# Hybrid encoder layer on eight cores: setup products made four at a time, weight casts placed earlier, another order in two mixers, last embedding scaled ahead

## The diff under test

- Setup products: the input and output operators were made one power at a time (six operations of 128x256 for each of 8 powers); now four powers share each operation (128x1024), and the two subtractions or additions no longer stand between dependent products. They are made ahead of the table `Etab`, which was made first. The 32 maps `R` were masked one at a time from one PSUM bank each; now four share a bank and one masking operation.
- Casts: GpSimd's casts for the weights start at FFN tile 36 instead of 50; five second-FFN down blocks instead of two are cast by tile 103.
- First and last mixer: the state-space input projection, the chunk transposes and chunk states run before the pooling projection; the pooling sums move from ahead of the scan to the steps of the GELU, on scratch columns of another buffer. ScalarE's side is reordered in the same way, and one of its waits goes.
- Last window: GpSimd multiplies the embedding by its norm's root ahead of the gate, into float32 scratch; VectorE then gates it and adds it to `h`, where GpSimd did the scaling and the addition behind VectorE's gating. The first three gate tiles run interleaved over k as each piece of the norm is ready.

```diff
--- before.py
+++ after.py
@@ -92,10 +92,14 @@
         number_sum(("mix", w))
         rm_nr[("mix", w)] = len(rm_nr) + 1
         hm_nr[("mix", w)] = 8 * len(hm_nr)
-        number(*[("P", w, mt) for mt in range(4)])
+        pooling = [("P", w, mt) for mt in range(4)]
+        if 0 < w < n_win - 1:
+            number(*pooling)
         number(*[("Z", w, s) for s in range(4)])
         number(("U", w, 0), ("U", w, 1))
         number(*[("V", w, q4) for q4 in range(4)])
+        if not 0 < w < n_win - 1:
+            number(*pooling)
 
     def number_x(xw):
         number_sum(("x", xw))
...
@@ -138,7 +142,7 @@
     number_x(0)
     number_x(1)
     number(*[("PT", g) for g in range(32)])
-    number(*[("R", g) for g in range(32)])
+    number(*[("R", g4) for g4 in range(8)])
     number_front(0)
     number_back(0)
     for i in range(LAST - 1):
@@ -172,7 +176,7 @@
         phases.append((f, w, range(n0, len(loads))))
 
     def front_back(w):
-        return {2: [("win_pool", w)], 3: [("win_ssm", w)], 11: [("glu", w)], 15: [("wout0", w)], 17: [("wout1", w)]}
+        return {2: [("win_ssm", w)], 6: [("win_pool", w)], 11: [("glu", w)], 15: [("wout0", w)], 17: [("wout1", w)]}
 
...
@@ -185,7 +189,7 @@
     loads += [("gate0", LAST), ("gate1", LAST)]
     load_nr = {key: n for n, key in enumerate(loads)}
 
-    direct = [key for key in loads[0:19]] + [("win_pool", 0), ("win_ssm", 0)]
+    direct = [key for key in loads[0:19]] + [("win_ssm", 0), ("win_pool", 0)]
...
@@ -246,7 +250,7 @@
         tq1 = R2[:, 0:1024].rearrange("p (c g) -> p c g", g=16)
         tq2 = R2[:, 1024:2048].rearrange("p (c g) -> p c g", g=16)
         hnMf = hnM[:].rearrange("p a b -> p (a b)").bitcast(F32)
-        tA, tB = (R1[:, a:a + 528].rearrange("p (s c) -> p s c", s=8) for a in (0, 528))
+        t_mid, t_end = ([R[:, a:a + 528].rearrange("p (s c) -> p s c", s=8) for a in (0, 528)] for R in (R1, R2))
...
         sqM = hnM
         xr = yT[:].rearrange("p a b -> p (a b)").bitcast(F32).rearrange("p (a l) -> p a l", a=4)
+        eL = [a[:, m % 4 * 512:m % 4 * 512 + 512] for a in (R1[:, 2048:4096], R2[:]) for m in range(4)]
         Er, Ei = Etab[:, 0, :, :], Etab[:, 1, :, :]
...
@@ -276,7 +281,7 @@
         plf = pooled[:].rearrange("p a b -> p (a b)").bitcast(F32)
         s5b = plf[:, 0:512].rearrange("p (a g c) -> p a g c", a=2, g=16)
         s5c = plf[:, 512:1024].rearrange("p (a g c) -> p a g c", a=2, g=16)
-        gtmp = Uf[:, 0:128]
+        gtmp = Uf[:, 0:512].rearrange("p (g x) -> p g x", g=4)
         are, aim, ldt = s5a[:, 0, :], s5a[:, 1, :], s5a[:, 2, :]
...
@@ -537,6 +543,7 @@
             def ssm_in(w, s):
                 if s == 0:
                     pe.wait_ge(*loaded(("win_ssm", w)))
+                    pe.wait_ge(hnM_ready, hm_nr[("mix", w)] + 8)
                 key = ("Z", w, s)
                 begin(key)
                 for k in range(8):
@@ -625,14 +632,17 @@
                 yield
 
                 pe.wait_ge(pro_dve, 5)
-                for g in range(32):
-                    gp = g % 16
-                    hs = slice((g // 16) * 64, (g // 16) * 64 + 64)
-                    key = ("R", g)
+                for g4 in range(8):
+                    key = ("R", g4)
                     begin(key)
-                    pe.matmul(bank(key)[:, 0:128], lhsT=Pr[hs, gp, :], rhs=Qr[hs, gp, :], start=True, stop=False)
-                    pe.matmul(bank(key)[:, 0:128], lhsT=Pi[hs, gp, :], rhs=Qni[hs, gp, :], start=False, stop=True).then_inc(m_full, 1)
-                    if g % 6 == 5:
+                    for g in range(4 * g4, 4 * g4 + 4):
+                        gp = g % 16
+                        hs = slice((g // 16) * 64, (g // 16) * 64 + 64)
+                        o = bank(key)[:, (g % 4) * 128:(g % 4 + 1) * 128]
+                        pe.matmul(o, lhsT=Pr[hs, gp, :], rhs=Qr[hs, gp, :], start=True, stop=False)
+                        ins = pe.matmul(o, lhsT=Pi[hs, gp, :], rhs=Qni[hs, gp, :], start=False, stop=True)
+                    ins.then_inc(m_full, 1)
+                    if g4 in (0, 1, 3, 5):
                         yield
 
...
@@ -640,6 +650,24 @@
                 sum_mix(w)
                 yield
                 yield
+                yield
+
+                for s in (0, 1):
+                    ssm_in(w, s)
+                yield
+                for s in (2, 3):
+                    ssm_in(w, s)
+                yield
+
+                chunk_in(w, 0)
+                chunk_in(w, 1)
+                yield
+
+                chunk_state(w, 0)
+                chunk_state(w, 1)
+                yield
+                chunk_state(w, 2)
+                chunk_state(w, 3)
                 yield
 
                 pool_in(w, 0)
...
@@ -853,7 +863,18 @@
             ffn(LAST - 1, 2, front_back(LAST))
             ffn(LAST, 2, last_embeds())
             sum_ple(LAST)
-            for m in range(8):
+
+            pe.wait_ge(*loaded(("gate0", LAST)))
+            for m in range(3):
+                begin(("g", LAST, m))
+            for k in range(8):
+                pe.wait_ge(hnM_ready, hm_nr[("gate", LAST)] + k + 1)
+                for m in range(3):
+                    ins = pe.matmul(bank(("g", LAST, m)), lhsT=slot_of(("gate0", LAST))[:, (m * 8 + k) * 128:(m * 8 + k + 1) * 128],
+                                    rhs=hnM[:, k, :], start=k == 0, stop=k == 7)
+                    if k == 7:
+                        ins.then_inc(m_full, 1)
+            for m in range(3, 8):
                 ple_gate(LAST, m)
...
@@ -956,7 +977,7 @@
                 read_out(("U", w, gb), U[:, gb * 16:(gb + 1) * 16, :], bankb(("U", w, gb)).rearrange("p (g c) -> p g c", g=16))
 
             def chunk_state(w, q4):
-                if q4 == 0:
+                if q4 == 0 and 0 < w < LAST:
                     act.wait_ge(pool_ready, w + 1)
                 read_out(("V", w, q4), VV[:, :, q4 * 8:(q4 + 1) * 8].rearrange("p c r -> p r c"), bank(("V", w, q4)).rearrange("p (r c) -> p r c", r=8))
...
@@ -1432,6 +1453,62 @@
                 step(tt(S(33), p8i, S(32), ALU.mult))
                 step(ts(Etab[:, 1, 0, :], S(33), -1.0, None, ALU.mult))
                 yield
+                def bc(ap2, n):
+                    return ap2.unsqueeze(2).to_broadcast([128, 16, n])
+
+                T1 = sm[:, 14:30, :]
+
+                def cmul(o_r, o_i, xr_, xi_, yr, yi, t):
+                    step(tt(o_r, xr_, yr, ALU.mult))
+                    step(tt(t, xi_, yi, ALU.mult))
+                    step(tt(o_r, o_r, t, ALU.subtract))
+                    step(tt(o_i, xi_, yr, ALU.mult))
+                    step(tt(t, xr_, yi, ALU.mult))
+                    return tt(o_i, o_i, t, ALU.add)
+
+                bbr, bbi = bbar[:, 0, :, :], bbar[:, 1, :, :]
+                step(cmul(bbr, bbi, s5b[:, 0, :, :], s5b[:, 1, :, :], bc(S(10), 16), bc(S(11), 16), T1))
+
+                def by_power(dst, half):
+                    return dst[:, :, half * 64:half * 64 + 64].rearrange("p g (s c) -> p g s c", s=4)
+
+                def powers(ri, ks):
+
+                    return pw[:, ks, ri, :].rearrange("p k g -> p g k").unsqueeze(3).to_broadcast([128, 16, 4, 16])
+
+                def by_channel(a):
+                    return a.unsqueeze(2).to_broadcast([128, 16, 4, 16])
+
+                t1, t2 = (a.rearrange("p (g s c) -> p g s c", g=16, s=4) for a in (Uf, Sf))
+
+                def four(o_r, o_i, x_r, x_i, half, ks, last):
+
+                    o_r, o_i, y_r, y_i = by_power(o_r, half), by_power(o_i, half), powers(0, ks), powers(1, ks)
+                    tt(o_r, by_channel(x_r), y_r, ALU.mult)
+                    tt(t1, by_channel(x_i), y_i, ALU.mult)
+                    tt(o_i, by_channel(x_i), y_r, ALU.mult)
+                    step(tt(t2, by_channel(x_r), y_i, ALU.mult))
+                    yield
+                    step(tt(o_r, o_r, t1, ALU.subtract))
+                    last(tt(o_i, o_i, t2, ALU.add))
+                    yield
+
+                def maps_ready(ins):
+                    ins.then_inc(pro_dve, 1)
+                    dve.wait_ge(pro_dve, 4)
+
+
+                yield from four(Pr, Pi, bbr, bbi, 0, slice(7, 3, -1), step)
+                yield from four(Pr, Pi, bbr, bbi, 1, slice(3, None, -1), maps_ready)
+
+                for half in range(2):
+                    yield from four(Qr, Qni, s5c[:, 0, :, :], s5c[:, 1, :, :], half, slice(1 + 4 * half, 5 + 4 * half), step)
+
+                step(ts(Qni, Qni, -1.0, None, ALU.mult))
+                dve.tensor_copy(out=Qs[:, :, 0, :], in_=Qr)
+                step(dve.tensor_copy(out=Qs[:, :, 1, :], in_=Qni))
+                yield
+
                 for L in (1, 2, 4, 8, 16, 32):
                     er0, ei0 = Etab[:, 0, 0:L, :], Etab[:, 1, 0:L, :]
...
-
-                T1 = sm[:, 14:30, :]
-
-                def cmul(o_r, o_i, xr_, xi_, yr, yi, t):
-                    step(tt(o_r, xr_, yr, ALU.mult))
```

(133 more changed lines are left out.)

8 lines of the change are left out of this document (removed).

## The computation

```python
# x (8, 4096, 1024) f32, d_ff 2816, 32 state-space groups of 16 channels, 64 states each
h = x
h = h + 0.5 * swiglu(rmsnorm(h, ffn1_norm), w1, w3, w2)
z = rmsnorm(h, mix_norm) @ w_in                       # 512 state-space + 512 pooling columns
y_ssm = s5_mixer(z[..., :512], ...)                   # diagonal complex scan, gelu, sigmoid gate
y_pool = pool_mixer(z[..., 512:], w_pool, pool_scale) # windows 2, 4, 8, 16
h = h + concat(rmsnorm(y_ssm), rmsnorm(y_pool)) @ w_out
h = h + 0.5 * swiglu(rmsnorm(h, ffn2_norm), ...)
gate = sigmoid(rmsnorm(h, ple_gate_norm) @ w_ple_gate)
emb = rmsnorm(p @ w_ple_proj, ple_norm)
h = h + gate * emb
return rmsnorm(h, final_norm)
```

## The kernel as it stood

| | us |
|---|---|
| time, median of 3 (lowest to highest) | 2729.48 (2725.58 to 2752.85) |
| profiled execution, its own time | 2726.27 |
| its span, slowest core (all cores) | 2724.7 (2703.8 to 2724.7) |
| PE busy | 2461.5 (90%) |
| DVE busy | 1222.0 (45%) |
| ACT busy | 999.1 (37%) |
| POOL busy | 249.9 (9%) |

### Profiler output for the unedited kernel

How to read it: one execution, slowest core, us unless ns; L and a number is a source line. 1 busy time by engine, 2 the same in 40 slices (tenths; PEclk the granted TensorE clock), 3 DMA queues, 4 the chain that set the end, 5 groups by cost and what they waited for, 6 DMA issues and landing times.

```text
span 2724.7 us, 37782 instructions; the slowest of 8 cores (2703.8 to 2724.7 us)
## 1 busy us (share of the span) xinstructions
PE 2461.5 (90%) x13064; PEld 1119.6 (41%) x13064; DVE 1222.0 (45%) x2295; ACT 999.1 (37%) x1457; POOL 249.9 (9%) x214
## 2 busy tenths in 40 slices
PE   4579775879999999999999999999999999979895
PEld 1244332334444444444444444444444444434342
DVE  3773441343444544364434544364435443453323
ACT  4433331242533444252524344243424253223542
POOL 0000000100301012000301020100300030000203
PEclk9789887889999999999999999999999999999997
DMA  8768999588365435554465436544464535423451
GB/s 280 255 219 236 192 159 173 168 157 205 135 196 192 156 138 183 184 168 161 151 206 177 163 124 194 197 144 166 136 224 163 178 126 192 155 76 121 146 166 72
DMA packets 103031, 465.24 MB, mean 171 GB/s; under 512 B 11584, under 2 KB 11968, under 8 KB 70848
## 3 DMA queue, kind: packets, MB, share of 16 engines
q1 hardware_dynamic: 73296, 385.10, 42.9%
q0 software_dynamic: 8096, 24.77, 7.3%
q10 hardware_dynamic: 21456, 52.96, 5.8%
HBM read 451.39 MB, written 58.72 MB: 187 GB/s over the span
## 4 chain that ended last, share of the span: by engine, by line
PE 79%; DMA 8%; DVE 7%; issue 2%; ACT 2%; POOL 1%; SPq 0%; ACTq 0%; DVEq 0%; POOLq 0%
PE psum L423 38%; PE psum L436 22%; PE psum L404 12%; DMA sb_wslots<-wscratch 5%; DVE sb_R L1342 2%; PE psum L543 2%; PE psum L392 2%; DMA sb_hT<-wpack 2%; DMA sb_e_bf<-wpack 1%; PE psum L452 1%; PE psum L454 1%; DVE sb_vpool L1342 1%; DVE sb_R L1627 1%; DVE sb_hid L1342 1%; ACT L872 0%
## 5 line engine op out<-in xcount | busy, mean ns | idle before, releaser
L423 PE MATMUL psum<-sb_hnF,sb_wslots 128*128 128x512 bf16 x5632 | 1282.8, 384 | 55.7 <-DVE sb_hid L1342 37.2
L423 PEld LDWEIGHTS psum<-sb_hnF,sb_wslots 128*128 128x128 bf16 x5632 | 548.8, 99 | 727.7 <-issue 94.8
L436 PE MATMUL psum<-sb_hid,sb_wslots 128*128 128x512 bf16 x2816 | 626.5, 385 | 40.7 <-DMA sb_wslots<-wscratch 40.7
L1342 DVE TENSOR_TENSOR sb_hid<-sb_silu_t,psum 128x512 bf16<-128x512 f32 x352 | 241.7, 687 | 785.7 <-PE psum L423 643.0
L436 PEld LDWEIGHTS psum<-sb_hid,sb_wslots 128*128 128x128 bf16 x2816 | 278.0, 99 | 384.3 <-issue 61.8
L885 ACT ACTIVATE sb_silu_t<-psum 128x512 f32<-128x512 f32 x352 | 210.1, 597 | 413.0 <-PE psum L423 403.8
L863 ACT ACTIVATE sb_sqF<-sb_hT 128x512 bf16<-128x512 f32 x200 | 122.9, 628 | 613.3 <-DVE sb_hT L1388 602.6
L1388 DVE SCALAR_TENSOR_TENSOR sb_hT<-psum,sb_hT 128x512 f32<-128x512 f32 x128 | 88.5, 691 | 480.1 <-PE psum L436 480.1
L1979 POOL TENSOR_TENSOR sb_R<-sb_R,sb_rstdE 128x512 f32<-128x512 f32 x64 | 92.0, 1438 | 1239.1 <-DVE sb_R L1557 1239.1
L404 PE MATMUL psum<-sb_hnM,sb_wslots 128*128 128x512 bf16 x768 | 177.4, 385 | 24.1 <-ACT sb_vpool L876 14.7
L404 PEld LDWEIGHTS psum<-sb_hnM,sb_wslots 128*128 128x128 bf16 x768 | 75.8, 99 | 118.3 <-issue 31.0
(11 more groups left out here) (125 smaller groups left out, 1746.7 us busy)
## 6 DMA issues: line engine op xcount, KB each, us to landing
sb_wslots<-wscratch SPq DMA_DIRECT2D x211, 1024.0 KB, 5.2
sb_wslots<-wscratch SPq DMA_DIRECT2D x120, 704.0 KB, 4.6
sb_yT<-x SPq DMA_DIRECT2D x112, 256.0 KB, 6.4
sb_hT<-wpack SPq DMA_DIRECT2D x17, 1024.0 KB, 12.6
sb_hT<-x ACTq DMA_DIRECT2D x64, 256.0 KB, 4.2
out<-sb_hT ACTq DMA_DIRECT2D x64, 256.0 KB, 3.4
wscratch<-wpack POOLq DMA_DIRECT2D x15, 1024.0 KB, 46.9
wscratch<-sb_wslots ACTq DMA_DIRECT2D x13, 1024.0 KB, 10.2
```

Source lines behind the costliest of these rows:

```text
L423: ins = pe.matmul(up_bank(m, second), lhsT=slot_of(blk)[:, o:o + 128], rhs=hnF[:, k, :], start=k == 0, stop=k == 7)
L436: ins = pe.matmul(dn_bank(dt_), lhsT=slot_of(blk)[:, k * 128:(k + 1) * 128], rhs=hid[:, k, :], start=k == 0, stop=k == NM - 1)
L1342: return dve.tensor_tensor(out=o, in0=a, in1=b, op=op)
```

## Forecast, written ahead of the run

VectorE was taken to bound the setup, scratch reads the weight stream, a late scan the last mixer, GpSimd the end. Terms 42 + 8 + 15 = 65 us less, so about 2665 us, range 2638 to 2700.

## Timing with the edit

The edit saved 1.4% of the run time.

The changed kernel takes 0.986 of the time before (95% interval 0.9834 to 0.9891), about 37 us of 2729 us less; the forecast was 65 us less. On a second chip the ratio was 0.9857 (0.9841 to 0.9874). The profiled execution took 2697.95 us. Some executions of most kernels ran with one or both dies at a lower granted clock and were longer (the changed kernel's 3094.95 us at 0.81 for 0.97); the times and ratios here leave them out.

The account below looks back on a forecast made before the run.

Parts of the forecast that it names:

- 42 for setup and weight stream: Setup (80 to 200 us) and weight stream (380 to 650 us), counted together as DMA time filled: 42 us.
- 8 for the last mixer: Last mixer, 2400 to 2420 us: scan in time with state-space input first, some given back to pooling sums; 8 us.
- 15 for the end: End: VectorE's cheaper operations follow the gate's matmuls instead of GpSimd's pace, three tiles overlap the norm; 15 us, every core.
- the weight-stream term: Weight stream, 380 to 650 us: casts begun 14 tiles earlier fill about 36 us free DMA time of 100 to 200 us.
- strongest way to the other side: Earlier casts slow first-half direct loads by what they save later, pooling sums stall both mixers' FFN; about 2740 us.
- within 1%: Whole kernel: the time stays within 1% of the kernel before, chance 0.09.
- VectorE's saving: Setup, 80 to 200 us, bounded by VectorE: fewer product and masking operations take some 24 us off its chain.

## Afterwards

### Why the prediction was half right, and what failed in it

**Measured outcome and its cause.** The kernel became 1.4% faster, about 37 us, to some 2692 us. By the traces 15.0 us came behind the last FFN half and 13.2 us in the last mixer and the half behind it; the first three halves, where most was forecast, ended 5.9 us sooner by the medians of the profiled cores (9 us if the rest of the 37 is put there). So the gain comes from the end, the last mixer and a small part of the setup, and none of it from the earlier casts. The forecast was 65 us: 42 for setup and weight stream, 8 for the last mixer, 15 for the end. The direction and the last term were right, the mixer was larger than said, and the 42 was wrong. The time lies inside the stated 2638 to 2700 us, near its upper end; 5.6 us of it are luck, as they come from a step fewer in the mixer that the forecast did not see.

**The step that failed: the weight-stream term.** The forecast counted about 36 us of free DMA time between 100 and 200 us, let the earlier casts fill it, and booked "the DMA time filled, 42 us" as time won (no row gives the 6 us more). Taken alone on the kernel before, the new tile counts of the casts gave 1.0012 of its time; taken out of the changed kernel on the same chip they left 0.9844 for 0.9857. The second difference is 3.5 us in favour of the old counts, with intervals that overlap. So the casts won nothing, where they were to carry most of the 42 us. Three things say why; the first two are read from the traces, the third is argued from them:

- What did not fit. The casts start at tile 36, about 155 us. Ahead of the end of the first half the kernel before had free only 0.41 of 150 to 200 us and 0.20 of 200 to 250 us, 30 us in all. The gate block (glu), two output blocks and the first three up blocks are due in that half, 5.8 MB at the 7.6 us of all 16 engines that a written MB took: some 44 us, an estimate. The forecast counted the 36 us of 100 to 200 us, about half of which lies ahead of tile 36, and never priced a cast.
- Who paid. The direct float32 loads of the first half run on the same engines, and TensorE needed the next of them. Between 150 and 250 us the median landing time of a 704 KB load went from 7.6 to 19.4 us, and with the casts' old tile counts in the changed kernel it was 7.7 again (18.7 with the new ones, over three halves); the sixth down tile came 37.9 us after the fifth instead of 4.7 us, and a lead of 12.6 us became a lag of 18.7 us by the end of the half.
- Why filling did not add up. Weights live in 4 slots and casts start at counts of FFN tiles, so when TensorE stands still the transfers behind it also cease to be issued. The free time turned up again later: with early casts the first three halves have 97 us of it on the mean core, with the old counts in the same kernel 81 us (110 and 99 in the kernel before). The next two halves are shorter (26.1 us together: 232.3 and 152.4 us instead of 246.8 and 164.0), which only pays back the 29 us lost in the first, all but some 3 to 6 us.

The forecast's strongest way to the other side named just this theft from the direct loads. But it joined it to a stall in both mixers and to a time of about 2740 us, which lies in the band "within 1%" with its chance of 9%; it should have been weighed against its own term, where it takes away all that the casts were to bring.

**The setup.** VectorE's saving was real and of the forecast kind: 24 operations of 1220 ns for 96 of 425, 18 us less busy time in the first half on core 5 (122.0 for 140.2), where the forecast took 24 us off VectorE's chain. Alone it gave 0.9956 of the time, 12 us, with 10 us of lead at the end of the first half, of which the profiled execution kept 4. What the first mixer's new order adds is not shown: the changed kernel with the old casts ended its third half 7.5 us sooner than the kernel with the setup alone, which is less than the 9 us that two executions of the same code lie apart there. The forecast said that VectorE's saving is worth something only if the transfers behind it also come sooner, and so put one term, the filled time, for both. But the casts are issued at counts of tiles, so they move forward with the tiles by themselves: with the tile counts as they were, the setup alone kept a part of its saving, and moving the casts further ahead added nothing.

**The last mixer: 13.2 us for 8.** The reason given, that the scan comes too late because the pooling sums go first, holds: in the kernel before TensorE waited 10.47 us for the state ahead of the state-space output, and in the new order

```profile
2398.38 0.32 PE L458 MATMUL psum<-sb_RT,sb_U 128*64 128x128 bf16 x2 [5.53 <-DVE sb_Sabf L1687]
...
2425.41 0.59 PE L485 MATMUL psum<-sb_pooled,sb_wpool 128*128 128x512 bf16 x2 [3.15 <-DVE sb_pooled L1718]
```

(TensorE's timeline, core 5) the wait is 5.53 us, with 3.15 us given back for the pooling sums, as was said. The order, with what else changed in the mixer but the step, is worth 7.6 us, the 8 of the forecast. What was overlooked is a count: the new generators have one `yield` fewer ahead of the state-space output, 3 empty steps for 4. With that step given back the two halves are 5.6 us longer, and two waits return. Counted from 0, down block 6 reuses the slot of the first output block, which is then released one tile later, and TensorE waits 4.86 us for it. And the last output products, the sum and the norm fall behind the last down tile, where nothing covers them. In the changed kernel the last down tile stands behind that sum and covers ScalarE's root and VectorE's norm. TensorE's timeline there, core 5:

```profile
2503.61 0.38 PE L398 MATMUL psum<-sb_hnM,sb_onesb 128*128 128x512 bf16 x1 [0.54 <-DVE sb_hnM L1363]
...
2513.07 0.38 PE L398 MATMUL psum<-sb_sqF,sb_onesb 128*128 128x512 bf16 x1 [3.67 <-DVE sb_sqF L1363]
```

The tile, 4.91 us from 2503.84, lies between the two.

**The end: 15.0 us for 15.** Before, GpSimd's scaling and addition for 8 tiles followed VectorE's gating; now the embedding is scaled ahead, and the chain runs through the gate's matmuls. The chain of waits of the changed kernel, core 0:

```profile
2666.13 6.62 PE psum L873 x22
...
2673.57 8.81 PE psum L410 x40
...
2689.87 3.98 DVE sb_hT L1372 x6
```

No GpSimd piece is left on it: three gate tiles are done together in 6.62 us, five follow in 8.81 us, and the squares and the final norm come directly behind. The stretch behind the last half has nothing beside it; it is 49.6 us long in the three kernels without this part of the change and 34.5 to 34.7 in those with it. How much the embedding scaled ahead brings and how much the three gate tiles done together was not taken apart. The forecast gave durations for this term but did not write out how they make 15, so the exact hit is in part luck.

### What to carry to other kernels

Idle DMA time is not time won. Before moving transfers into it, price them in engine time, count the free time only from the moment they may start, and ask which load the compute engine needs next on the same engines; here 44 us of casts met 30 us of free time, and the direct loads paid. Where transfers are issued at counts of compute tiles and into a few slots, as here, time filled early can reopen later. Where pieces of one chain are placed beside tiles of another, count the empty steps too: here one step fewer put the last pieces under the cover of the last tile and released a weight slot sooner, 5.6 us.

### What the runs showed of the hardware

A float32 to bfloat16 cast from HBM to HBM by a DMA of GpSimd took 7.6 us of all 16 DMA engines for each MB written (4.73 MB in 36.0% of 100 us), where the direct float32 loads and the other transfers of SP's queue took 3.4 us per MB between the same times in the kernel before (14.67 MB in 49.9% of 100 us). Beside the casts that queue itself took 4.5 us per MB (9.30 MB in 41.5%), so a part of each price may be time that the transfers cost each other. While casts ran, a 704 KB load took 19.4 us to land instead of 7.6 (medians, core 5).

The first three FFN halves, which wait for transfers, ended up to 9 us apart in two profiled executions of the same code (646.2 and 655.5 us), while the eleven halves behind them took 1666.9 to 1667.1 us in each of the seven profiled executions compared here. A difference of a few us in the first three halves can't be read from one execution; one in halves 4 to 14 can. The last two halves with the old mixer took 338.5 to 340.1 us.
